# Two gate groups placed inside forget slabs, with the transfers and negations behind them put in another order

### Which function is being tuned?

```python
u = rmsnorm(h, pre_norm_w[layer])
p = jnp.einsum('bsd,de->bse', u, w_in[layer])
lru_x, lru_gate, q, f_raw, v, hgrn_gate = jnp.split(p, split_at, axis=-1)
xc = causal_depthwise_conv(lru_x, conv_w[layer], conv_b[layer])
y_lru = rg_lru(xc, ...) * jax.nn.silu(lru_gate)
f = lb + (1.0 - lb) * jax.nn.sigmoid(f_raw.astype(f32))
o = hgrn2_chunked(heads(jax.nn.silu(q.astype(f32))), heads(1.0 - f),
                  heads(v.astype(f32)), heads(jnp.log(f)))
o = rmsnorm(o, hgrn_gnorm_w[layer].reshape(HGRN_HEADS, HGRN_DV)).reshape(bsz, seq, D_HGRN)
y_hgrn = (o * jax.nn.silu(hgrn_gate.astype(f32))).astype(dt)
y = jnp.einsum('bsm,md->bsd', jnp.concatenate([y_lru.astype(dt), y_hgrn], axis=-1), w_out[layer])
h = h + rmsnorm(y, post_norm_w[layer]).astype(dt)
```

### What does the change do?

TensorE makes the fourth gate group (`gate_group(3)`, pairs q6 and q7) between the two halves of the slab F3 and no longer ahead of it, and the fifth (`gate_group(4)`, pairs q8 and q9) between the halves of F5. GpSimd issues the load of the high part of pair F3 ahead of the low parts of q8 and q9, and that of V2 ahead of the low parts of V3 and q10. ScalarE negates q8 in head 3, ahead of `hist_decay(3)`, q9 behind it, V3 in head 5 ahead of `hist_decay(5)`, and q10 and V2 behind it.

```diff
@@ gpsimd
                 low("F", 2)
                 high("q", 8)
                 high("q", 9)
+                high("F", 3)
                 low("q", 8)
                 low("q", 9)
-                high("F", 3)
                 low("F", 3)
                 high("V", 3)
                 high("q", 10)
+                high("V", 2)
                 low("V", 3)
                 low("q", 10)
-                high("V", 2)
                 low("V", 2)
@@ scalar
+                    if h == 3:
+                        minus_part("q", 8)
+                    elif h == 5:
+                        minus_part("V", 3)
                     hist_decay(h)
                     if h == 1:
                         minus_part("q", 6)
                         minus_part("q", 7)
                         minus_part("F", 2)
-                    elif h == 2:
-                        minus_part("q", 8)
+                    elif h == 3:
                         minus_part("q", 9)
-                    elif h == 3:
                         minus_part("F", 3)
-                    elif h == 4:
-                        minus_part("V", 3)
+                    elif h == 5:
                         minus_part("q", 10)
-                    elif h == 5:
                         minus_part("V", 2)
@@ tensor
-                def slab(name, i):
+                def slab(name, i, between=None):
...
+                        if between and half == 0:
+                            between()
                     ins.then_inc(prod_done, 1)
...
-                gate_group(3)
-                slab("F", 3)
+                slab("F", 3, lambda: gate_group(3))
...
-                gate_group(4)
-                slab("F", 5)
+                slab("F", 5, lambda: gate_group(4))
```

### What did one profiled run look like?

How to read it: one execution, slowest core, us unless ns; L and a number is a source line. 1 busy time by engine, 2 the same in 40 slices (tenths; PEclk the granted TensorE clock), 3 DMA queues, 4 the chain that set the end, 5 groups by cost and what they waited for, 6 DMA issues and landing times.

```text
span 416.8 us, 4656 instructions; the slowest of 8 cores (414.7 to 416.8 us)
## 1 busy us (share of the span) xinstructions
PE 405.4 (97%) x1910; PEld 335.0 (80%) x1910; DVE 230.1 (55%) x243; ACT 246.6 (59%) x229; POOL 56.3 (14%) x99
## 2 busy tenths in 40 slices
PE   8999999999999999999999989989999999999994
PEld 7887888888888888888888768878888888888673
DVE  2797986495696239457145141542515639364762
ACT  4694679556995387792467827474576317206611
POOL 0003680020020101002401112012000100000000
PEclk9999999999999999999999999999999999999998
DMA  7974929558259467525798996867935318726201
GB/s 207 322 233 156 191 52 227 133 102 300 58 87 215 148 151 168 127 58 109 208 189 242 220 260 163 226 112 216 246 83 151 66 36 253 252 103 205 98 0 50
DMA packets 11109, 66.94 MB, mean 161 GB/s; under 512 B 1616, under 2 KB 1616, under 8 KB 4944
## 3 DMA queue, kind: packets, MB, share of 16 engines
q0 software_dynamic: 7488, 50.33, 50.4%
q1 hardware_dynamic: 3456, 16.30, 12.4%
q10 hardware_dynamic: 144, 0.00, 0.0%
HBM read 66.11 MB, written 0.52 MB: 160 GB/s over the span
## 4 chain that ended last, share of the span: by engine, by line
PE 88%; DMA 9%; ACT 1%; issue 1%; DVE 0%; DVEq 0%; SPq 0%; ACTq 0%
PE prod L1328 29%; PE prod L1340 21%; PE mix L1389 10%; PE mix L1340 7%; PE prod L1275 6%; DMA hi<-pairs 5%; PE prod L1521 4%; DMA lo<-pairs 3%; PE mix L1328 3%; PE prod L1516 2%; PE prod L1414 2%; PE mix L1427 1%; DMA R<-xT 1%; PE mix L1405 1%; PE mix L1398 1%
## 5 line engine op out<-in xcount | busy, mean ns | idle before, releaser
L1328 PE MATMUL prod<-xh,hi 128*128 128x512 f32 x208 | 81.3, 391 | 0.0
L1328 PE MATMUL prod<-xh,lo 128*128 128x512 f32 x208 | 81.0, 389 | 0.0
L1328 PE MATMUL prod<-xl,hi 128*128 128x512 f32 x208 | 80.9, 389 | 0.0
L562 ACT ACTIVATE lo<-hi 128x2048 fp32r<-128x2048 f32 x22 | 41.8, 1908 | 43.6 <-DMA hi<-pairs 43.6
L1340 PE MATMUL prod<-hi,xh 128*128 128x512 f32 x128 | 50.5, 394 | 0.0
L1340 PE MATMUL prod<-lo,xh 128*128 128x512 f32 x128 | 49.9, 390 | 0.0
L1340 PE MATMUL prod<-hi,xl 128*128 128x512 f32 x128 | 49.8, 389 | 0.0
L1328 PEld LDWEIGHTS prod<-xh,lo 128*128 128x128 f32 x208 | 39.0, 188 | 8.2
L1328 PEld LDWEIGHTS prod<-xh,hi 128*128 128x128 f32 x208 | 39.1, 188 | 8.0
L1328 PEld LDWEIGHTS prod<-xl,hi 128*128 128x128 f32 x208 | 39.1, 188 | 8.0
L419 POOL DMA_DIRECT2D lo<-pairs x22 | 19.0, 881 | 130.5 <-ACT lo L562 130.5
(11 more groups left out here) (236 smaller groups left out, 727.7 us busy)
## 6 DMA issues: line engine op xcount, KB each, us to landing
hi<-pairs POOLq DMA_DIRECT2D x22, 1024.0 KB, 8.1
lo<-pairs POOLq DMA_DIRECT2D x22, 1024.0 KB, 9.7
WO<-w_out SPq DMA_DIRECT2D x4, 2048.0 KB, 10.7
gwh<-gates POOLq DMA_DIRECT2D x4, 512.0 KB, 8.5
gwl<-gates POOLq DMA_DIRECT2D x4, 512.0 KB, 6.1
raw<-pairs SPq DMA_DIRECT2D x3, 512.0 KB, 16.3
XC<-xT SPq DMA_DIRECT2D x3, 512.0 KB, 13.0
I<-xT SPq DMA_DIRECT2D x2, 512.0 KB, 8.6
```

Source lines behind the costliest of these rows:

```text
L562: A(lo[i][:], hi[i][:], ACT.Copy, scale=-1.0).then_inc(minus_high, 1)
L1328: ins = M(product(g)[:, half * HALF:(half + 1) * HALF], w[:, i % 2, k], u[:, half, k], start=(first and k == 0), stop=(last and k == KD - 1))
```

### How fast was the old version?

| | us |
|---|---|
| median of 3 runs (419.54 to 473.05) | 419.83 |
| profiled execution, its own time | 418.54 |
| span of its slowest core | 416.8 (cores: 414.7 to 416.8) |
| TensorE matmul busy | 405.4 (97% of the span) |
| ScalarE busy | 246.6 (59%) |
| VectorE busy | 230.1 (55%) |
| GpSimd busy | 56.3 (14%) |

### What was predicted before the run?

TensorE was taken to bound the kernel where the change acts, idle in only three places between 205 and 360 us. Removing 2.7 + 1.3 = 4.0 us of waits gave 416.0 us, with a range of 415.0 to 419.0 us.

### Did it help?

New time over old: 0.9892, so faster.

The changed kernel takes 414.79 us (median of 4 runs, 414.67 to 416.39) against 419.76 us of the kernel before (median of 4 runs, 419.54 to 473.05). The ratio is 0.9892 with a 95% interval of 0.9873 to 0.991: 4.5 us less by the ratio (3.8 to 5.3), 5.0 us by the two medians. The two profiled executions took 418.54 and 414.67 us; their spans are 416.8 and 412.9 us, 3.9 us apart.

A forecast was written before the change was run, and what follows sets the result against it.

The forecast's parts named there:

- the bound of 2%: Whole kernel: no change over 2% without a new stall of over 12 us; faster 0.01, within 0.97, slower 0.02.
- the two old waits: TensorE: the fourth gate group's for q6 and q7 lose 2.7 us, the second gate's transposes' for copied keys 1.3 us.
- half a slab of 5.4 us of matmuls ahead of the group shelters the landings of q6 and q7: Fourth gate group: F3's first 24 matmuls run where it waited; q6 reached at about 244.5 us, 2.7 us go.
- the high load of pair F3: ScalarE's negation of F3: the earlier load lands before 266 us, so 1.3 us of the keys' copy wait goes.
- the fifth group's move is a shelter for late low loads: Slab F5: q9's low load is issued at about 266 us, but its use moves to about 279 us.
- the negation of q8 "takes the place of" ScalarE's idle time: ScalarE: q8's negation fills the 1.71 us in which it waits for the scan.
- the bad case: Low loads of q9 and V2 take 15.8 us; TensorE waits about 2.5 and 3.5 us: 422 us.
- The sum of 4.0 us off: Whole kernel: 2.7 us for q6 and q7 plus 1.3 us for the keys' copy, 1.0% off.

### Why was the prediction right, and where it was not?

The forecast was 416.0 us, a range of 415.0 to 419.0 us and 97 in 100 for a change within 2%. The time changed by -1.1% (ratio 0.9892, 0.9873 to 0.991): the direction, the bound of 2% and the way in which the two old waits go were right. The median of 414.79 us is 1.2 us below the forecast and 0.2 us below the range; the ratio's 4.5 us, taken off the 419.83 us that the forecast started from, give 415.3 us, inside it.

- The main cause: TensorE, which bounds the kernel, no longer stands idle at three places between 238 and 275 us (2.7 us for the low parts of q6 and q7, the weight pairs of the fourth gate group; 1.5 us for ScalarE's copy of a head's keys). In the changed kernel none of the eight cores waits there. The stretch from the third gate group to the sixth shrank from 121.19 to 117.29 us, which is the whole 3.9 us between the two spans.
- That half a slab of 5.4 us of matmuls ahead of the group shelters the landings of q6 and q7: right. TensorE came to q6 at 243.19 us (forecast about 244.5 us) and did not wait. In the kernel with the first half of the change alone it did not wait there either.
- That the high load of pair F3, issued earlier and ahead of the low loads, lands before ScalarE comes to it at 266 us: right. ScalarE negated the pairs q9 and F3 back to back from 263.09 us and copied the keys 5.2 us earlier than before. The whole 1.5 us went, not 1.3 us.
- That the fifth group's move is a shelter for late low loads: right, and worth more than the forecast said. It was treated as a way to keep from losing. With that group put back alone the kernel took 421.57 us (ratio 1.0053), because q8 and q9 come 3.4 to 4.5 us late on every core. With the first half of the change alone (the fourth group inside F3, with the loads and negations of q8, q9 and F3) it took 420.92 us, with the second half alone (the fifth group inside F5, with those of V3, q10 and V2) 420.75 us. Each half alone is slower than the kernel before, by 0.4%; together they are 1.1% faster. The first half takes the old waits away and makes new ones of 3.2 to 3.8 us for q8 and q9; the second half shelters those and has no gain of its own.
- That the negation of q8 "takes the place of" ScalarE's idle time: right (1.90 us at 260.43 us, the exponential at 262.23 us). Its other side was not seen: with the gate groups moved and the old order kept, ScalarE stands in front of high parts that are asked for later, and the kernel took 430.28 us. With the new order but the groups at their old places it took 426.40 us: the groups then waited up to 7.0 us for q6 to q9. Places and order are of use only together.
- V2's low part was put only into the bad case. It does come late in the common one: it was issued at 298.95 us, took 14.37 us, and cost 0.9 us on the slowest core of the profiled run and 0.4 us on another. The sum of the forecast put this term at nothing.
- The sum of 4.0 us off met the 3.9 us between the two profiled spans, and that is in part luck. It left out V2's 0.9 us, and it priced a wait at the idle time that the profile shows. TensorE was also busy 0.6 us less for the same matmuls (117.00 and 116.42 us of the two stretches), which fits that the matmuls next to a wait follow each other more slowly: around the wait for q7 2.1 us were lost for an idle time of 1.86 us. The full account is 2.7 + 1.5 - 0.9 + 0.6 = 3.9 us.
- The step that missed the time is the last one, from 4.0 us off to 416.0 us and a low end of 415.0 us. The sum was taken off the median of 419.83 us and rounded up, but it came from the profile of an execution of 418.54 us, 1.3 us under that median. Other executions have longer waits: in one of 421.33 us the slowest core waited 2.1 + 2.6 us in the same places and then ran at half clock. The changed kernel's profiled execution (414.67 us) is an ordinary one. Profile against profile the change is 3.9 us, by the ratio 4.5 us, median against median 5.0 us.

What makes the difference between these three is not settled. The interval of the change, 3.8 to 5.3 us, holds them all, so it may be chance. Averaged over the runs that the ratios compare, the mean core went from 416.5 to 412.4 us (4.1 us) and the slowest from 418.1 to 413.4 us (4.7 us), and mean clocks under 0.9945 went from 39 of 88 core readings to 1 of 32. The half clock does not explain it, as far as it was tested: with the waits of the kernel before filled by extra matmuls no reading was low, and the time was the same (ratio 1.0002, 0.9989 to 1.0014). In the kernel before the fall mostly stood ahead of a second wait, which took it up. Where no such wait followed it did cost time: with the first half of the change alone the waits averaged 3.7 us against 3.2 us before, half clock followed on six cores, and the mean span of the eight cores was 417.4 against 415.9 us (profiled executions).

### What carries over to other kernels?

Where one engine is busy 97% of the time, its few waits, with what they cost around them, are the ceiling of what a reordering can give, and a shelter of ready work in front of a late operand takes them away whole. Such a move delays what the sheltered work frees: the loads behind it, and every in-order engine that stands in front of those loads. So the place of the work, the order of the loads and the order of the engine that prepares them are one change; test the parts together, since each alone can lose. Price a wait at more than its idle time where the engine is slow to start again or its clock falls behind it. And before taking a sum off a median, see whether the profile it came from is one of a fast or of an ordinary run.

### What did the runs show of the hardware?

- Half clock after short waits. Idle times of 1.8 to 2.6 us in an otherwise full TensorE were followed by half clock, 1.2 GHz, on some cores and not on others: behind the wait for q7 on 2 of 8 cores in one run and on 5 of 8 in another of the same program. Matmuls of 512 columns started every 0.43 us in place of 0.227 us. The page "TensorE: Matmul & The Clock Gate" of the Trainium skill, section "What's actually happening", names the same two states, 1.2 and 2.4 GHz; by its section "Wait — 56ns, not 53.3ns?" such matmuls start every 426.7 ns at the lower one, and the trace agrees with 0.43 us, and every 215.7 ns at the upper one, where the trace has 0.227 us; for this kernel the measured 0.227 us holds.
- The fall that was measured matmul by matmul cost 1.7 us of TensorE's time (9 matmuls in 3.75 us and not in 2.04 us), but not always is it the kernel's time: where a later wait is set by another engine, it is swallowed there, as the waits of 0.5 us or less on the five cores that fell, against 0.7 to 2.6 us on the three that did not, show.
- A wait costs more than its idle time even at full clock: 2.1 us for an idle time of 1.86 us.
- A low load (1 MB, added onto what is there) took 9.7 us in the median before and 10.5 us after. V2's took 14.37 us, issued 1.8 us behind the one ahead of it, and q9's 11.35 us with the first half of the change alone.
